# Scaling the softmax probabilities on VectorE instead of ScalarE, in a hybrid decoder step

### What does this kernel compute?

```python
def fox_attend(q, k, v, f_q, f_k, q_pos, k_pos):
    s = jnp.einsum('nqhd,nkhd->nhqk', q, k).astype(jnp.float32) * ATTN_SCALE
    s = s + jnp.swapaxes(f_q, 1, 2)[:, :, :, None] - jnp.swapaxes(f_k, 1, 2)[:, :, None, :]
    mask = k_pos[None, :] <= q_pos[:, None]
    s = jnp.where(mask, s, -jnp.inf)
    p = jax.nn.softmax(s, axis=-1)
    return jnp.einsum('nhqk,nkhd->nqhd', p.astype(v.dtype), v)
```

### What was edited?

The scaling by the reciprocal of the row sum moves from ScalarE to VectorE: `share` now issues the reciprocal, waits for it (`link` makes the engine wait for its own instruction), and multiplies the probabilities in place. ScalarE's `scale_probs` is gone, and `ri_done` with it (`r_done` is declared in its place and not used). ScalarE now copies the transposed blocks of step s-1 after the exponential of step s, one step sooner than before. The high and low parts of the finished head pairs (`pair_hi`, `pair_lo`) come one step sooner as well.

```diff
@@ ScalarE @@
-            def scale_probs(s):
-
-                act.wait_ge(ri_done, s + 1)
-                n = P * (s % QT + 1)
-                act.wait_ge(exp_done, s + 1)
-                act.activation(prob[:, s % 2, 0:n], prob[:, s % 2, 0:n], ACT.Copy, scale=soft[:, 2, s % 4:s % 4 + 1])\
-                   .then_inc(p_ready, 1)
-
...
                 if s >= 1:
-                    scale_probs(s - 1)
-                if s >= 2:
-                    copy_probs(s - 2)
-                if s % (2 * QT) == 3 and s > 2 * QT:
+                    copy_probs(s - 1)
+                if s % (2 * QT) == 2 and s > 2 * QT:
                     pair_hi(s // (2 * QT) - 1)
...
-            scale_probs(H * QT - 1)
-            copy_probs(H * QT - 2)
             copy_probs(H * QT - 1)
             pair_hi(PAIRS - 1)
@@ VectorE @@
             def share(s):
 
                 dve.wait_ge(exp_done, s + 1)
-                dve.reciprocal(ri[:, s % 4:s % 4 + 1], rs[:, s % 4:s % 4 + 1]).then_inc(ri_done, 1)
+                link(dve.reciprocal(ri[:, s % 4:s % 4 + 1], rs[:, s % 4:s % 4 + 1]))
+                n = P * (s % QT + 1)
+                dve.tensor_scalar(prob[:, s % 2, 0:n], prob[:, s % 2, 0:n], ri[:, s % 4:s % 4 + 1], None, ALU.mult)\
+                   .then_inc(p_ready, 1)
...
-                if s % (2 * QT) == 4 and s > 2 * QT:
+                if s % (2 * QT) == 3 and s > 2 * QT:
                     pair_lo(s // (2 * QT) - 1)
```

More of the change, by code:

```diff
@@ L280, in build @@
         xh_done, xl_done, sq_done, ssq_done = sem("xh_done"), sem("xl_done"), sem("sq_done"), sem("ssq_done")
-        stat_done, sqrt_done, ri_done = sem("stat_done"), sem("sqrt_done"), sem("ri_done")
+        stat_done, sqrt_done, r_done = sem("stat_done"), sem("sqrt_done"), sem("r_done")
         ah_done, al_done, cyh_done = sem("ah_done"), sem("al_done"), sem("cyh_done")
```

### Where does the old version spend its time?

One profiled execution on the slowest core, in us unless ns is written; L12 is line 12 of the kernel. 1 busy time (PEld: TensorE's weight loads), 2 busy tenths in 40 slices (PEclk: granted clock), 3 DMA queues, 4 the chain that ended last, 5 costly groups with the idle time before them and its releaser, 6 DMA issues.

```text
span 1318.6 us, 22885 instructions
## 1 busy us (share of the span) xinstructions
PE 1270.3 (96%) x9658; PEld 1204.0 (91%) x9658; DVE 613.7 (47%) x828; ACT 472.6 (36%) x757; POOL 161.4 (12%) x181
## 2 busy tenths in 40 slices
PE   6999898799999999999999999989999999999998
PEld 5998883356999999999999999989999999999998
DVE  5586688634353334243344444663533433433431
ACT  5634446544343123133133333633431321321321
POOL 3046820200210000000000222042000000000000
PEclk9999997899999999999999999999999999999999
DMA  5331330230242222222222222212222222222211
GB/s 153 99 110 37 91 122 27 70 114 32 96 128 83 78 96 97 74 87 95 96 73 88 96 83 78 97 37 86 75 96 96 73 89 96 95 65 94 96 65 68
DMA packets 111754, 113.17 MB, mean 86 GB/s; under 512 B 6414, under 2 KB 105882, under 8 KB 111663
## 3 DMA queue, kind: packets, MB, share of 16 engines
q1 hardware_dynamic: 110111, 107.50, 25.3%
q0 software_dynamic: 1472, 4.44, 1.2%
q10 hardware_dynamic: 88, 0.02, 0.0%
HBM read 107.21 MB, written 5.16 MB: 85 GB/s over the span
## 4 chain that ended last, share of the span: by engine, by line
PE 85%; DVE 5%; POOL 4%; ACT 2%; issue 2%; DMA 1%; SPq 0%; ACTq 0%; POOLq 0%; DVEq 0%
PE ps L656 75%; PE ps L825 2%; PE ps L847 2%; DVE c_f L1523 2%; POOL nat_buf L559 2%; PE ps L912 1%; POOL nat_buf L566 1%; DMA w_raw<-in_w_in_ab 1%; PE ps L838 1%; PE ps L886 1%; PE ps L802 1%; POOL nat_buf L564 1%; PE ps L940 1%; POOL A_lo L631 1%; DVE w_lo L1442 1%
## 5 line engine op out<-in xcount | busy, mean ns | idle before, releaser
L656 PE MATMUL ps<-A_hi,w_hi 128*128 128x272 f32 x1408 | 293.3, 289 | 7.7 <-DVE xT L1468 4.1
L656 PE MATMUL ps<-A_lo,w_hi 128*128 128x272 f32 x1408 | 291.9, 289 | 0.0
L656 PE MATMUL ps<-A_hi,w_lo 128*128 128x272 f32 x1408 | 290.8, 288 | 0.0
L1095 ACT ACTIVATE w_hi<-w_raw 128x1024 fp32r<-128x1024 f32 x180 | 188.9, 1050 | 264.6 <-DVE xT L1731 249.3
L656 PE MATMUL ps<-B_hi,w_hi 128*128 128x272 f32 x1280 | 266.0, 289 | 0.0
L656 PE MATMUL ps<-B_lo,w_hi 128*128 128x272 f32 x1280 | 265.0, 288 | 0.0
L656 PE MATMUL ps<-B_hi,w_lo 128*128 128x272 f32 x1280 | 263.9, 288 | 0.0
L656 PEld LDWEIGHTS ps<-A_hi,w_hi 128*128 128x128 f32 x1408 | 221.6, 189 | 10.1 <-ACT xT L1125 4.5
L1442 DVE TENSOR_TENSOR w_lo<-w_raw,w_hi 128x1024 fp32r<-128x1024 f32 x180 | 220.6, 1226 | 6.3 <-ACT w_hi L1095 6.3
L656 PEld LDWEIGHTS ps<-A_hi,w_lo 128*128 128x128 f32 x1408 | 221.7, 189 | 0.0
L656 PEld LDWEIGHTS ps<-A_lo,w_hi 128*128 128x128 f32 x1408 | 220.3, 189 | 0.0
(11 more groups left out here) (273 smaller groups left out, 1080.0 us busy)
## 6 DMA issues: line engine op xcount, KB each, us to landing
w_raw<-in_w_ff_up SPq DMA_DIRECT2D x64, 512.0 KB, 4.4
w_raw<-in_w_ff_down SPq DMA_DIRECT2D x64, 512.0 KB, 4.2
w_raw<-in_w_in_ab SPq DMA_DIRECT2D x20, 512.0 KB, 4.7
w_raw<-in_w_in_c SPq DMA_DIRECT2D x16, 512.0 KB, 4.1
w_raw<-in_w_out_ab SPq DMA_DIRECT2D x8, 512.0 KB, 4.6
k_pg<-in_cache_k SPq DMA_DIRECT2D x16, 256.0 KB, 3.1
v_pg<-in_cache_v SPq DMA_DIRECT2D x16, 256.0 KB, 3.7
w_raw<-in_w_out_c SPq DMA_DIRECT2D x8, 512.0 KB, 4.0
```

The lines of the kernel that those rows point to most:

```text
L656: mm = pe.matmul(ps[:, 2 * s + half, 0:HALF], wt[:, j % 4, k, :], mv[:, k, half * HALF:(half + 1) * HALF], start=(k == 0 and at_ == 0), st ...
L1095: act.activation(w_hi[:, j % 4], w_raw[:, b % 2, :, P * (j % 2):P * (j % 2) + P], ACT.Copy)\
```

### How fast was the old version?

| | us |
|---|---|
| median of 3 runs (lowest, highest) | 1321.09 (1320.33, 1323.37) |
| the profiled execution's own time | 1320.33 |
| its span in the profile | 1318.6 |
| busy over the span: TensorE, VectorE, ScalarE | 1270.3, 613.7, 472.6 |
| busy in 200 to 250 us: TensorE, VectorE, ScalarE | 39.8, 42.2, 30.1 |

### Did it help?

The edit cost 0.76% of the run time.

| | us |
|---|---|
| changed kernel, median of 4 runs (lowest, highest) | 1331.46 (1329.55, 1332.28) |
| kernel before, median of 4 runs beside it | 1320.71 (1319.83, 1323.37) |
| ratio, with its 95% interval | 1.0076 [1.0057, 1.0095] |

The change makes the kernel slower by 0.76%. Forecast were 1320.6 us and no change, with 1325.0 us as the upper end.

The account below looks back on a forecast made before the run. The prediction took no one engine to bound the softmax stage, and TensorE to bound the following stages. Its terms, 2.7 - 3 = -0.3 us or no change, led to 1320.6 us, between 1316.0 and 1325.0.

Parts of the forecast that it names:

- VectorE's added time: Softmax stage of the prompt attention: scaling on VectorE adds 0.42 us a step, about 0.33 multiply and 0.09 wait.
- The second term: VectorE's multiply waits on the reciprocal in each softmax step, some 0.09 us, an estimate.
- The scaling beside the convolution: Up to the 24th step: 10 us added to VectorE, group-start waits shrink about 1.6 us each, about 2.7 us loss.
- The gain in the last eight steps: Last eight steps, no convolution: VectorE mostly idle, TensorE loses 2 to 3 us of its waits; 3 us in the sum.
- the sum of -0.3 us: Whole change: 2.7 us loss less 3 us gain gives -0.3 us, or no change.
- TensorE passes the difference of the stage on: Stages following the softmax stage are bound by TensorE and pass its time difference on; no size of its own.
- The strongest slower case: VectorE's waits don't shrink; convolution steps pay 6 us, tail returns 2: about 1325 us. Slower by over 0.2%: chance 0.27.

### Why was the prediction wrong?

**The main cause.** The change was forecast to make no difference (1320.6 us, 1325.0 us at most) and made the kernel 10.7 us slower (1331.46 against 1320.71 us, ratio 1.0076). The main cause is not the moved scaling but a side effect in the diff: the copies of a finished head pair (the high part on ScalarE, the low part on VectorE) were put one step sooner, to where TensorE has only just begun the product that they read. In both engines' programs they stand ahead of other work, which they held up: at one pair ScalarE stood 4.08 us at the high part, so that the next exponential started 3.7 us after its maximum was ready, and VectorE stood 3.29 us at the low part ahead of its convolution. With only these two copies put back, the changed kernel took 1324.6 us, 6.9 us less; with only these two put early in the kernel before, it took 1331.8 us, against 1322.1 us beside it. VectorE's waits at the three low parts that the change moves were 0 us before, 8.9 us after, 0.9 us with the copies put back, and 10.0 us with only the copies early.

**The step that failed.** The prediction spoke only of the scaling. That the pair's copies come a step sooner was in the diff, but got no term in the sum, as if an earlier place in a program were free. The kernel before had shown what it depends on. Its product with the values began at 239.56 us in step 17. The high part of that pair stood behind the next exponential and scaling and started at 241.96, when the product had ended, and the low part at 242.71, behind the next maximum, without idle time:

```profile
239.56 2.37 PE L847 MATMUL ps<-pT,v_nat 128*64 128x512 f32 x8
...
241.96 0.60 ACT L1246 ACTIVATE A_hi<-ps 128x512 fp32r<-128x512 f32 x1 [0.23 <-PE ps L847]
...
242.71 0.67 DVE L1622 TENSOR_TENSOR A_lo<-ps,A_hi 128x512 fp32r<-128x512 f32 x1
```

One step sooner, both meet the product at its start. The product of 8 matmuls took 2.37 us at the full clock and 4.53 us at half of it. In the changed kernel VectorE's waits were 0.89 us where it took 2.37 us, and 3.29 and 4.75 us where it took 4.53 us.

**VectorE's added time, right.** Forecast were 0.42 us a step, 0.33 us for the multiply and 0.09 us for its wait on the reciprocal. The second term was an estimate for which no row was shown. From the start of the reciprocal to the first convolution tap, VectorE took 0.39, 0.45, 0.52 and 0.59 us for steps of 128 to 512 columns, where it had been 0.07: 0.42 us more on average, 0.12 us up to the multiply's start (0.19 instead of 0.07 us) and 0.30 us from there.

**The scaling beside the convolution, right in kind.** The forecast was a loss of 2.7 us up to step 24: 10 us of added work, less 7.3 us by which VectorE's waits at the starts of the groups of four steps would shrink, some 1.6 us each. With the pair's copies put back, so that only the scaling and ScalarE's copies of the transposed blocks have moved, the maximum of step 24 came 69.9 us after that of step 0, against 66.2 us: 3.7 us. The waits at steps 8, 12, 16 and 24 were 2.24, 2.49, 2.16 and 3.66 us in the kernel before and 2.05, 0, 0.20 and 2.50 us in this one, and there was none at step 20 in either. They shrank by 5.8 us, less than was needed, and unevenly: two all but vanished and one stayed. Three of these rows with the pair's copies put back:

```profile
212.58 0.29 DVE L1600 TENSOR_REDUCE soft<-ps 128x1 f32<-128x128 f32 x1 [2.05 <-PE ps L804]
...
234.27 0.29 DVE L1600 TENSOR_REDUCE soft<-ps 128x1 f32<-128x128 f32 x1 [0.20 <-PE ps L804]
...
258.49 0.29 DVE L1600 TENSOR_REDUCE soft<-ps 128x1 f32<-128x128 f32 x1 [2.50 <-PE ps L804]
```

**The gain in the last eight steps, too high.** The forecast was 3 us, to balance the loss. The same two traces give 24.1 us from step 24 to the end of the stage, against 24.9 us: 0.8 us. The gain was to come out of TensorE's waits for the scaled probabilities, and in these steps they had been only 3.6 us; they were 3.3 us with the scaling moved. One reason is visible: GpSimd adds up the layer norm's sums before and during these eight steps, and during them a scaling of 256 columns beside such an addition took 1.51 us instead of 0.35 us, with the transpose waiting 2.10 us for it. Two more were lengthened before step 24 (0.99 and 0.70 us against 0.35 and 0.42 us). With five of six additions cut to 32 columns only the scaling of 0.99 us was still long, and in that trace step 24 to the end took 22.0 us, with 2.2 us of TensorE's waits: 2.9 us less than before, about the forecast gain. About half of that further 2.1 us is TensorE's same work done at a higher granted clock (0.92 instead of 0.86; 18.8 instead of 19.8 us), and the median of the runs was only 1.5 us lower, which their scatter doesn't confirm. So GpSimd's additions are a likely part of the gain that was missing, but how large a part isn't shown. The moved scaling as a whole cost 0.19% [0.09%, 0.28%], 2.5 us, where -0.3 us was forecast: inside the forecast range, with two terms out by 1 and 2.2 us, both the same way. (From 1321.1 us the sum of -0.3 us gives 1320.8 us, and 1320.6 us was forecast.) That TensorE passes the difference of the stage on was right: 10.0 us of the changed kernel's 10.7 us appear in the stage.

**The upper end, for a wrong reason.** The strongest slower case was 1325 us, by waits of VectorE that don't shrink since TensorE's product with the values runs at the lower clock. The clock did fall: TensorE's granted clock between 240 and 260 us was 0.62 after, 0.83 before. The columns of these rows are length, then busy us with instructions in brackets for PE, PEld, DVE, ACT and POOL, then granted clock, DMA share and GB/s; changed kernel:

```profile
240.00:250.00 10.00, 7.88 (x23) 3.55 (x22) 6.53 (x13) 3.06 (x8) 0.00 (x0) 0.66 0.00 0
250.00:260.00 10.00, 6.30 (x14) 2.73 (x15) 9.71 (x19) 2.95 (x9) 2.96 (x2) 0.58 0.16 58
```

Kernel before:

```profile
240.00:250.00 10.00, 6.83 (x29) 3.32 (x28) 9.79 (x19) 6.18 (x17) 1.59 (x2) 0.86 0.00 0
250.00:260.00 10.00, 8.99 (x34) 4.65 (x34) 5.32 (x13) 4.96 (x14) 3.27 (x2) 0.80 0.33 107
```

In 20 us the rows have 37 matmuls instead of 63. Over the stage the same scores, transposes and products took 77.2 us instead of 73.0 us (29.6 + 29.2 + 18.4 against 27.7 + 27.7 + 17.6). With only the pair's copies back it was 72.7 us, and with only the copies early in the kernel before 76.5 us, so the extra 4.2 us at the lower clock came with the early copies; they are part of the loss and not a cause beside it. The two durations of the product belong to the two levels of the clock, 1.2 and 2.4 GHz, as the same view shows for one product at each, the slow one in the changed kernel and the fast one in the kernel before:

```profile
242.76:247.20 4.44, 4.44 (x9) 1.67 (x8) 1.84 (x4) 0.38 (x1) 0.00 (x0) 0.50 0.00 0
239.56:241.90 2.34, 2.34 (x10) 1.05 (x9) 2.27 (x5) 1.56 (x4) 0.00 (x0) 1.00 0.00 0
```

The Trainium skill, "TensorE: Matmul & The Clock Gate", section "What's actually happening", names these same two levels; the trace agrees, with granted clocks of 0.50 and 1.00 and durations of 4.53 and 2.37 us, a ratio of 1.91.

**What stays open.** How much each early copy costs by itself isn't settled. With only VectorE's put back the kernel took 1328.9 us, and with both put back 1324.6 us. With only ScalarE's put back it took 1326.5 us twice, with a mean granted clock of 0.985, and 1336.4 us twice, with 0.978. So either copy alone costs time, but the two pairs of runs are 10 us apart, and whether the two costs add can't be said. Nor do the early copies and the moved scaling add: 9.7 us for the copies alone in the kernel before, 2.5 us for the scaling alone, 10.7 us together. The moved scaling was only measured together with ScalarE's copies of the transposed blocks, which also come one step sooner; ScalarE's waits ahead of them grew from 1.5 to 29.2 us, and no run separates the two. What ScalarE's scaling cost before was not measured alone either. With no scaling anywhere (and the attention then undivided by its row sums) the kernel took 1311.9 us, 12.6 us below VectorE's scaling with the copies back and 10.2 us below the kernel before.

### What carries over to other kernels?

When a diff moves a wait to an earlier place in an engine's program, price the move by itself: find in the trace when the awaited work starts and ends, and what the engine would have done in that time. An instruction that found its input ready may have done so only because other work stood ahead of it. Where a change has a main idea and such small moves beside it, put each back alone before judging the idea: here the idea cost 0.2%, and two changed step numbers cost the rest.

### What did the runs show of the hardware?

VectorE's multiply by a per-row scalar, fp32 in place in SBUF, took 0.29, 0.35, 0.42 and 0.49 us for 128 to 512 columns: 0.07 us for each further 128. ScalarE took 0.39 to 0.71 us for the same.

Such a multiply can be held up by GpSimd. It took 1.51 us for 256 columns beside GpSimd's addition of 544 columns (1.33 us), and ended 0.15 us after it; VectorE's record shows it starting 0.03 us before the addition. The Trainium skill, "SBUF — State Buffer", section "Who interferes with whom", says that a VectorE `tensor_scalar` in its two-port mode and a GpSimd instruction take turns at a shared port pair, and that whichever comes later waits until the other is done. The trace agrees as to the full block. Which of the two came first it doesn't settle here, since the records' starts would have VectorE first. In another place the order is plain: a multiply of 256 columns whose record starts 0.49 us into an addition of 1.33 us took 0.99 us and also ended 0.15 us after it.
